# Delta-rule heads: 64 sample tokens spread over 128 slots, their two state products split into column and row groups of TensorE

### Which function is being tuned?

```python
def gated_delta_chunked(q, k, v, g, beta, state):
    '''Per token: S <- exp(g) S; S <- S + k (beta (v - S^T k))^T; o = S^T q.'''
    ...
    def step(s, inp):
        val, kc, qk_c, qd, kd, gl = inp
        u = val - jnp.einsum('bhcd,bhde->bhce', kc, s)
        o = jnp.einsum('bhcd,bhde->bhce', qd, s) + jnp.einsum('bhcj,bhje->bhce', qk_c, u)
        s = s * gl[..., None, None] + jnp.einsum('bhcd,bhce->bhde', kd, u)
        return s, o
```

### What does the change do?

The eight sample sequences are put in pairs at columns 0, 32, 64 and 96 of the third unit: 16 tokens, then 16 columns of zeros. `knm` becomes two tiles of 128 columns (first and second sequence of each pair). The keys' product is now eight products of 32 weight columns, each into its own group of 32 output partitions, two per group. `um` holds four state columns for 128 slots instead of eight; the state update is two products of 64 rows by 512 columns, one for each half of the slots, issued together at the end of the head's chain. The first of them no longer stands ahead of the second chunk's values. VectorE writes `kn`, `qn` and `vv` in two operations each instead of one, and `knm` in two copies. Once in the program, the decay projection of the third unit takes 64 products of 16 weight columns instead of 16 of 64.

```diff
-        sin, um = view(six, at, NBATCH, P), view(six, at, NBATCH, P)
+        sin, um = view(six, at, NBATCH, P), view(six, at, 4, P)
-        knm, qkd, ... = view(seven, at, NBATCH * 72), ...
+        knm, qkd, ... = view(seven, at, 2, P), ...
+        slot = sb("slot", [P, 5])
+        def slots(x):
+            return x[:, TP:TP + P].rearrange("p (q n) -> p q n", q=4)[:, :, 0:2 * TS]
+        def sampled(x):
+            return x[:, TP:TOKENS].rearrange("p (q n) -> p q n", q=4)
...
             for t in range(UNITS):
-                n = P if t < 2 else NS
                 for kt in range(KT):
-                    last = mat(ps[2][0:n, 32 * t:32 * t + 32], hT[:, kt, t * P:t * P + n], ab_w[:, 32 * kt:32 * kt + 32],
-                               start=kt == 0, stop=kt == KT - 1)
+                    for q in range(4 if t == 2 else 1):
+                        r0, n = (32 * q, 2 * TS) if t == 2 else (0, P)
+                        at_ = t * P + q * 2 * TS
+                        last = mat(ps[2][r0:r0 + n, 32 * t:32 * t + 32], hT[:, kt, at_:at_ + n], ab_w[:, 32 * kt:32 * kt + 32],
+                                   start=kt == 0, stop=kt == KT - 1, skip_group_check=t == 2)
...
-                for b in range(NBATCH):
-                    last = mat(ps[7][0:NS, 384:512], knm[:, b * NS:(b + 1) * NS], sin[:, b, :], start=b == 0, stop=b == NBATCH - 1)
+                for c in two:
+                    for q in range(4):
+                        last = mat(ps[7][32 * q:32 * q + 32, 384:512], knm[:, c, 32 * q:32 * q + 32], sin[:, 2 * q + c, :],
+                                   start=c == 0, stop=c == 1, skip_group_check=True)
                 last.then_inc(ks_done, 1)
...
-                pe.wait_ge(um_ready, h1)
-                umf = um.rearrange("p b e -> p (b e)")
-                mat(ps[6][:, :], kd[:, 2, :], umf[:, 0:512], start=True, stop=True).then_inc(sn_done, 1)
                 pe.wait_ge(r_ready, 2 * h + 2)
                 mat(ps[7][:, 0:P], tt[:, 1, :], vb[:, 1, :], start=True, stop=True).then_inc(u_done, 1)
                 fill(3)
...
                 mat(ps[4][:, P:2 * P], kd[:, 1, :], uu[:, 2, :], start=True, stop=True).then_inc(so_done, 1)
-                mat(ps[7][:, :], kd[:, 2, :], umf[:, 512:1024], start=True, stop=True).then_inc(sn_done, 1)
+                pe.wait_ge(um_ready, h1)
+                for q in two:
+                    r = slice(64 * q, 64 * q + 64)
+                    last = mat(ps[6 + q][:, :], kd[r, 2, :], um[r, :, :], start=True, stop=True)
+                last.then_inc(sn_done, 1)
...
-                st(v.tensor_tensor(kn[:, 0:TOKENS], cv[:, 1, :], nrm[:, 1, :], ALU.mult))
+                v.tensor_tensor(kn[:, 0:TP], cv[:, 1, 0:TP], nrm[:, 1, 0:TP], ALU.mult)
+                st(v.tensor_tensor(slots(kn), sampled(cv[:, 1, :]), sampled(nrm[:, 1, :]), ALU.mult))
...
-                v.tensor_copy(knm.rearrange("p (b s) -> p b s", s=72)[:, :, 0:TS],
-                              kn[:, TP:TOKENS].rearrange("p (b s) -> p b s", b=NBATCH)).then_inc(knm_ready, 1)
+                for c in two:
+                    at_ = slice(c * TS, (c + 1) * TS)
+                    last = v.tensor_copy(knm[:, c, :].rearrange("p (q n) -> p q n", q=4)[:, :, at_], slots(kn)[:, :, at_])
+                last.then_inc(knm_ready, 1)
...
-                g.tensor_tensor(um, uu[:, 1, :].unsqueeze(1).to_broadcast([P, NBATCH, P]),
-                                bm[:].unsqueeze(2).to_broadcast([P, NBATCH, P]), ALU.mult).then_inc(um_ready, 1)
+                g.tensor_tensor(um, uu[:, 1, :].unsqueeze(1).to_broadcast([P, 4, P]),
+                                slot[:, 0:4].unsqueeze(2).to_broadcast([P, 4, P]), ALU.mult).then_inc(um_ready, 1)
```

More of the change, by code:

```diff
@@ L185, in build @@
         six = ring[:, 6, :]
-        sin, um = view(six, at, NBATCH, P), view(six, at, NBATCH, P)
+        sin, um = view(six, at, NBATCH, P), view(six, at, 4, P)
         at = [0]
         seven = ring[:, 7, :]
-        knm, qkd, tt, tn = view(seven, at, NBATCH * 72), view(seven, at, UNITS, P), view(seven, at, UNITS, P), view(seven, at, UNITS, P)
+        knm, qkd, tt, tn = view(seven, at, 2, P), view(seven, at, UNITS, P), view(seven, at, UNITS, P), view(seven, at, UNITS, P)
         zs = view(seven, at, TOKENS)
@@ L657, in head @@
                 pe.wait_ge(qd_ready, h1)
-                mat(ps[5][:, 256:TOKENS], uu[:, 1, :], qkd[:, 2, 0:NS], start=True, stop=False, skip_group_check=True)
+                mat(ps[5][:, 256:TOKENS], uu[:, 1, :], qkd[:, 2, :].rearrange("p (q n) -> p q n", q=4)[:, :, 0:2 * TS], start=True, stop=False, skip_group_check=True)
                 for b in range(NBATCH):
                     c = slice(TP + b * TS, TP + (b + 1) * TS)
-                    mat(ps[5][:, c], sin[:, b, :], qn[:, c], start=False, stop=b == NBATCH - 1, skip_group_check=True)
+                    at_ = TP + 32 * (b // 2) + TS * (b % 2)
+                    mat(ps[5][:, c], sin[:, b, :], qn[:, at_:at_ + TS], start=False, stop=b == NBATCH - 1, skip_group_check=True)
                 pe.wait_ge(s1_ready, h1)
                 mat(ps[7][:, 2 * P:3 * P], kn[:, P:2 * P], s1, start=True, stop=True).then_inc(ks_done, 1)
-                pe.wait_ge(um_ready, h1)
-                umf = um.rearrange("p b e -> p (b e)")
-                mat(ps[6][:, :], kd[:, 2, :], umf[:, 0:512], start=True, stop=True).then_inc(sn_done, 1)
                 pe.wait_ge(r_ready, 2 * h + 2)
@@ L962, in _ @@
             act.wait_ge(ab_done, 1)
-            for u in range(UNITS):
-                n = P if u < 2 else NS
-                last = fn(ab[0:n, u, :], ps[2][0:n, 32 * u:32 * u + 32], ACT.Copy)
+            for u in two:
+                fn(ab[:, u, :], ps[2][:, 32 * u:32 * u + 32], ACT.Copy)
+            for q in range(4):
+                r = slice(32 * q, 32 * q + 2 * TS)
+                last = fn(ab[r, 2, :], ps[2][r, 64:96], ACT.Copy)
             last.then_inc(sp_a, 1)
@@ L1381, in _ @@
             st.wait()
-            st(v.memset(gz[NS:P, 32:48], 0.0))
+            st(v.tensor_tensor(slot[:, 0:4], bm[:, 0:4], bm[:, 4:8], ALU.add))
+            st(v.tensor_reduce(slot[:, 4:5], bm[:], AX, ALU.add))
+            st.wait()
+            st(v.tensor_scalar(gz[:, 32:48], gz[:, 32:48], slot[:, 4:5], None, ALU.mult))
             st.wait()
@@ L1396, in _ @@
             for pad in (qn, kn, vv):
-                v.memset(pad[:, TOKENS:], 0.0)
+                v.memset(pad[:, TP:], 0.0)
             v.memset(knm, 0.0)
@@ L1433, in silu @@
                 dve.wait_ge(tanh_ready, 3 * h + j + 1)
-                out_ = cv[:, j, :] if j < 2 else vv[:, 0:TOKENS]
-                v.scalar_tensor_tensor(out_, th[:, j, :], 1.0, cv[:, j, :], ALU.add, ALU.mult)\
-                    .then_inc(silu_ready if j < 2 else v_ready, 1)
+                if j < 2:
+                    v.scalar_tensor_tensor(cv[:, j, :], th[:, j, :], 1.0, cv[:, j, :], ALU.add, ALU.mult).then_inc(silu_ready, 1)
+                else:
+                    v.scalar_tensor_tensor(vv[:, 0:TP], th[:, j, 0:TP], 1.0, cv[:, j, 0:TP], ALU.add, ALU.mult)
+                    v.scalar_tensor_tensor(slots(vv), sampled(th[:, j, :]), 1.0, sampled(cv[:, j, :]), ALU.add, ALU.mult)\
+                        .then_inc(v_ready, 1)
             def guarded(h):
@@ L1455, in head @@
                     taps(nxt)
-                st(v.tensor_tensor(kn[:, 0:TOKENS], cv[:, 1, :], nrm[:, 1, :], ALU.mult))
-                v.scalar_tensor_tensor(qn[:, 0:TOKENS], cv[:, 0, :], float(P) ** -0.5, nrm[:, 0, :], ALU.mult, ALU.mult)\
+                v.tensor_tensor(kn[:, 0:TP], cv[:, 1, 0:TP], nrm[:, 1, 0:TP], ALU.mult)
+                st(v.tensor_tensor(slots(kn), sampled(cv[:, 1, :]), sampled(nrm[:, 1, :]), ALU.mult))
+                v.scalar_tensor_tensor(qn[:, 0:TP], cv[:, 0, 0:TP], float(P) ** -0.5, nrm[:, 0, 0:TP], ALU.mult, ALU.mult)
+                v.scalar_tensor_tensor(slots(qn), sampled(cv[:, 0, :]), float(P) ** -0.5, sampled(nrm[:, 0, :]), ALU.mult, ALU.mult)\
                     .then_inc(qk_ready, 1)
                 st.wait()
-                v.tensor_copy(knm.rearrange("p (b s) -> p b s", s=72)[:, :, 0:TS],
-                              kn[:, TP:TOKENS].rearrange("p (b s) -> p b s", b=NBATCH)).then_inc(knm_ready, 1)
+                for c in two:
+                    at_ = slice(c * TS, (c + 1) * TS)
+                    last = v.tensor_copy(knm[:, c, :].rearrange("p (q n) -> p q n", q=4)[:, :, at_], slots(kn)[:, :, at_])
+                last.then_inc(knm_ready, 1)
                 dve.wait_ge(rows_done, h1)
@@ L1485, in head @@
                 dve.wait_ge(ks_done, 2 * h + 1)
-                v.scalar_tensor_tensor(vb[0:NS, 2, :], ps[7][0:NS, 384:512], hs[0:NS, NBEG + 2:NBEG + 3], vb[0:NS, 2, :],
+                v.scalar_tensor_tensor(vb[:, 2, :], ps[7][:, 384:512], hs[:, NBEG + 2:NBEG + 3], vb[:, 2, :],
                                        ALU.mult, ALU.add).then_inc(r_ready, 1)
@@ L1521, in head @@
```

(7 more changed lines are left out.)

### What did one profiled run look like?

The page is one execution under the profiler, slowest core; times in us unless marked ns, Lnnn a source line. Parts: engine busy times, 40 slices in busy tenths (PEclk is TensorE's granted clock), DMA queues, the critical chain, the costliest instruction groups (busy, mean ns, idle before and its releaser), DMA issues.

```text
span 3863.1 us, 51091 instructions
## 1 busy us (share of the span) xinstructions
PE 3257.6 (84%) x18104; PEld 2218.8 (57%) x18104; DVE 1787.1 (46%) x4190; ACT 622.4 (16%) x1638; POOL 818.5 (21%) x921
## 2 busy tenths in 40 slices
PE   8989999999998899999899999978765666665564
PEld 7767777777776679999787888745410000000000
DVE  2396655555564300002633333357964444444444
ACT  1001222222221100001111111122221111111111
POOL 1000221212211000000122222223233333333332
PEclk9999999999999889999999999979855555555555
DMA  5433323333331348887699999999999999999997
GB/s 193 145 132 116 113 90 107 113 105 108 107 102 61 126 143 290 294 288 259 259 419 419 417 419 417 419 407 417 393 360 419 418 416 418 416 415 414 415 416 301
DMA packets 201144, 1089.73 MB, mean 282 GB/s; under 512 B 27089, under 2 KB 68945, under 8 KB 73617
## 3 DMA queue, kind: packets, MB, share of 16 engines
q0 software_dynamic: 92160, 671.13, 42.3%
q1 hardware_dynamic: 101760, 394.97, 28.7%
q10 hardware_dynamic: 7120, 22.22, 1.5%
HBM read 1056.59 MB, written 31.65 MB: 282 GB/s over the span
## 4 chain that ended last, share of the span: by engine, by line
PE 53%; DMA 30%; DVE 10%; issue 5%; ACT 1%; POOL 0%; DVEq 0%; SPq 0%; ACTq 0%; POOLq 0%
DMA branches<-in_peer_u,idx 25%; PE psum L497 24%; PE psum L561 15%; DMA ring<-in_peer_u,idx 4%; DVE branches L1801 2%; DVE branches L1354 2%; PE psum L919 1%; DVE ring L1801 1%; PE psum L634 1%; PE psum L643 1%; PE psum L640 1%; PE psum L737 1%; PE psum L338 1%; PE psum L620 1%; PE psum L710 1%
## 5 line engine op out<-in xcount | busy, mean ns | idle before, releaser
L1801 DVE CUSTOM_DVE_ANT_0 ring<-ring,psum 128x1024 f32<-128x1024 f32 x480 | 566.9, 1219 | 653.9 <-DMA ring<-in_peer_u,idx 621.0
L497 PE MATMUL psum<-hT,ring 128*128 128x128 f32 (+2 forms) x4800 | 803.4, 328 | 30.2 <-DMA ring<-in_w_glu 11.7
L497 PEld LDWEIGHTS psum<-hT,ring 128*128 128x128 f32 x4800 | 719.9, 196 | 106.6 <-issue 32.7
L902 PE MATMUL psum<-shared,selb 24*128 24x512 bf16 x1280 | 306.9, 524 | 457.1 <-DVE dots L1801 453.9
L902 PEld LDWEIGHTS psum<-shared,selb 24*128 24x128 bf16 x1280 | 57.1, 96 | 1028.0 <-DVE dots L1801 939.8
L561 PE MATMUL psum<-hT,ring 128*128 128x320 f32 x2112 | 625.1, 435 | 9.6 <-DMA ring<-in_w_att 7.9
L561 PEld LDWEIGHTS psum<-hT,ring 128*128 128x128 f32 x2112 | 381.6, 191 | 142.2 <-issue 14.5
L1214 ACT ACTIVATE ge<-dots 128x1 f32<-128x1 f32 x320 | 94.4, 295 | 1507.8 <-DVE dots L1801 1507.8
L1801 DVE CUSTOM_DVE_ANT_0 branches<-branches,psum 128x1024 f32<-128x1024 f32 x160 | 189.0, 1219 | 250.9 <-DMA branches<-in_peer_u,idx 250.5
L497 PE MATMUL psum<-branches,ring 128*128 128x128 f32 (+1 forms) x2048 | 295.6, 303 | 6.2 <-ACT shared L1150 6.2
L497 PEld LDWEIGHTS psum<-branches,ring 128*128 128x128 f32 x2048 | 286.1, 192 | 9.9 <-issue 9.9
(11 more groups left out here) (387 smaller groups left out, 3323.4 us busy)
## 6 DMA issues: line engine op xcount, KB each, us to landing
ring<-in_w_merge SPq DMA_DIRECT2D x160, 1024.0 KB, 5.1
ring<-in_w_head SPq DMA_DIRECT2D x64, 1024.0 KB, 4.8
ring<-in_w_outp SPq DMA_DIRECT2D x32, 1024.0 KB, 7.0
ring<-in_w_pq SPq DMA_DIRECT2D x32, 1024.0 KB, 8.9
ring<-in_w_att SPq DMA_DIRECT2D x24, 1024.0 KB, 4.9
ring<-in_w_mem SPq DMA_DIRECT2D x16, 1024.0 KB, 4.7
ring<-in_w_glu SPq DMA_DIRECT2D x16, 1024.0 KB, 7.9
out_qkv_out<-ring ACTq DMA_DIRECT2D x16, 520.5 KB
```

The lines of the kernel that those rows point to most:

```text
L497: last = mat(out, ring[:, j, (k0 + kt) * P:(k0 + kt + 1) * P], src[:, kt, :], start=kt == 0, stop=kt == kts - 1)
L902: last = mat(ps[q][:, :], selb[32 * q:32 * q + 24, j, :], hb[32 * q:32 * q + 24, g_, :], start=True, stop=True)
L1801: v.tensor_tensor_reduce(out=u, in0=u, in1=x, scale=1.0, scalar=0.0, op0=ALU.mult, op1=ALU.add, accum_out=dots[:, g_, j, half_:half_ + 1]) ...
```

### How fast was the old version?

| | |
|---|---|
| median of 3 runs | 3865.18 us (3860.28 to 3868.9) |
| the profiled execution | 3864.85 us, its span 3863.1 us |
| granted TensorE clock, mean over the span | 0.838 |
| PE busy | 3257.6 us (84%), 18104 matmul records |
| DVE busy | 1787.1 us (46%) |
| POOL busy | 818.5 us (21%) |
| ACT busy | 622.4 us (16%) |
| chain that ended last | PE 53%, DMA 30%, DVE 10%, issue 5%, ACT 1% |

### Faster or slower?

Change in run time: -0.24%.

The changed kernel takes 3856.76 us (median of 16 runs, 3849.22 to 3863.15), the kernel before 3867.39 us (median of 16, 3859.45 to 3872.48). The ratio is 0.9976, with a 95% interval of 0.9968 to 0.9985: 10.6 us, or 0.24%, faster. The two profiled executions differ by less, 3864.85 and 3862.14 us.

What follows compares the result with a forecast made beforehand. The prediction took TensorE's stream in the head loop as the bound. Its terms, -19 us for the keys' product, +3 for switching and +4 for the decay projection, summed to -12 us: 3853 us, between 3842 and 3864.

Steps and rivals of the forecast that it cites:

- TensorE sets the pace in the head loop: Head loop: TensorE hardly waits, projection pieces fill every gap, so whatever leaves its stream shortens the span.
- The keys' product gives 1.1 to 1.3 us a head, since column groups run four at a time: Keys' product in each head: falls to 0.5 to 0.8 us with four groups, about 19 us less in 16 heads.
- The first product of the state update filled a wait, so taking it out gives nothing: Before the second chunk's values: that product fills TensorE's wait for VectorE; removed, the time becomes idle, gaining next to nothing.
- Three microseconds for switching to the row groups, and nothing for the wait: State update at head's end: overlapping pair costs about its second product's former cost, plus 3 us switching; emptied wait gives nothing.
- The prediction's sign for this: Expert stage, taken as evidence for the state update's pair: row groups there overlap about twofold.
- Four microseconds for the 96 added records of the decay projection: Third unit's decay projection: 96 added short records cost at most 10 us, an estimated 4 us with narrower weights.
- VectorE's extra small operations fit into its wait for TensorE: VectorE in each head: about half a microsecond of extra operations fits into its 1.01 us wait.
- The sum: Whole kernel: -19 us keys' product, +3 switching, +4 decay projection, giving -12 us.
- The way to the other side, that no groups overlap, with 3883 us: Rival: keys' product keeps its length, pair adds 0.86 us a head, projection 4 us; slower had chance 0.09.

### Why was the prediction right in its sum, and which steps missed?

The prediction was 3853 us, 12 us below the kernel before; 10.6 us were measured. The main cause of the gain is the keys' product in four column groups: it takes 1.32 us less in each of the 16 heads, and with this part of the change alone the kernel took 3844.44 us beside 3867.99, 23.5 us less. The state update in row groups gives about half of that back: it leaves TensorE idle for 0.44 us in each head, and around the end of that idle time the granted clock fell to half in eight of the fifteen heads that were compared, which cost 1.66 us each.

**TensorE sets the pace in the head loop: right.** It is busy in the whole stretch of the heads before the change, and 1.32 us taken from its stream shortened each head from 56.49 to 55.17 us.

**The keys' product gives 1.1 to 1.3 us a head, since column groups run four at a time: right, just above the upper end, with 1.32 us.** Its sixteen records went from 1.96 to 0.64 us. The Trainium skill, page "TensorE: Matmul & The Clock Gate", section "Measured speedup vs the span model", gives 3.07 times for four tiles of 32 rows and 2.38 for three of 32 columns, both with 512 moving columns. The trace is in line with that for four tiles of 32 columns and 128 moving columns: 1.96 over 0.64 is 3.1.

**The first product of the state update filled a wait, so taking it out gives nothing: nearly right in its size, but it stopped one step early.** The prediction held that the product behind the wait starts at the same time with or without the one that was taken out. It started earlier, 0.91 us after the second chunk's key product instead of 1.17, so before the change it had stood behind the other product's stream and not only behind VectorE. But it then took 0.33 us to the next product instead of 0.22, so only 0.15 us a head was gained. Idle time remained, 0.44 us, and the prediction took it as free and did not ask what it does to the clock. Rows of the changed kernel show a granted clock of 1.00 in the wait, with TensorE streaming the eight-column products just before it, then 0.50 for three microseconds in such a head, then 1.00. These are the two levels, 1.2 and 2.4 GHz. The same page of the Trainium skill, section "What's actually happening", says that the gate chooses between these two by how busy the array has lately been; the trace agrees, in that each of the eight falls begins in that idle stretch or at most 1.1 us behind it. That the wait is the cause, and not the groups, two runs show. With the kernel before and only that product moved to the end, without any group in the head loop, the clock fell in every second head, and the kernel took 3894.02 us beside 3867.99. With the whole change and two projection pieces in the wait, the clock stayed at 1.00 in the head loop, a head took 54.7 us, and the kernel took 3836.88 us.

**Three microseconds for switching to the row groups, and nothing for the wait: right in the net.** A head of the whole change without a fall of the clock takes 55.42 us, and one with the column groups alone 55.17; 0.25 us in 15 heads is 3.8 us. It is 0.40 us for the pair (1.06 us to the next product instead of 0.86 for the single product in its place, the rest just before and behind it), less the 0.15 us at the wait. The two halves do overlap: one after the other they would take 1.72 us. The prediction's sign for this was weak: it took a ratio of 2.2 between the summed lengths and the busy time of the expert stage's row groups, but products over the full array show nearly as much in the profile of the kernel before, 4800 records of 328 ns in 803.4 us, or 1.96.

**Four microseconds for the 96 added records of the decay projection: wrong, in its sign too.** The prediction priced them as records one after the other. But the 64 products of 16 weight columns stand in four column groups as well, and run at once like the keys' product: the third unit's records took 1.91 us where they had taken 3.62, both at half clock, 1.7 us less. TensorE's next product came 1.22 us after the last of them instead of 0.60, behind six copies on ScalarE instead of three, so about 1.1 us was left as a gain. (The records of all three units together covered 13.35 us before and 11.15 after, and 12.63 with the column groups alone; there the stretch before the third unit differs too, 9.7, 9.2 and 10.7 us, by when the clock fell.)

**VectorE's extra small operations fit into its wait for TensorE: right.** That wait was 1.01 us a head before and is 1.11 after.

**The sum.** With 1.07 us less in each of 15 heads, as in those without a fall, the loop would have given 16 us. The falls took back 8 times 1.66, or 13.3 us, in the profiled execution, where the loop is only 2.5 us shorter. The medians differ by more, and they are of executions for which the number of falls is not recorded: the whole change gave 10.6 us and its column part 23.5 us, so the row part cost 12 to 13 us, and by a rough estimate from 3.8 us of switching and 1.66 us for a fall, about five heads fell in a typical run. That the prediction came near is thus partly luck: the 8 to 9 us of clock that it left out were matched by 4 us charged for a projection that became 1.1 us shorter, and by 21 us instead of 19 from the keys' product. Why the clock falls in some heads and not in others is open; the same idle time stands in the seven heads without a fall.

**The way to the other side, that no groups overlap, with 3883 us: ruled out** by the 0.64 us of the keys' product.

### What carries over to other kernels?

Work that fills a wait of TensorE is not free to remove: taking it out gained 0.15 us a head here, and the idle time cost 1.66 us in each head where the clock fell behind it. When a product is made shorter or moved, put other ready work of TensorE into the hole, here two projection pieces, which turned 10.6 us of gain into 31 us. And when products are split, look at every product that is split: a term that was added as a cost, the narrower decay projection, ran in column groups too and became shorter. Read the granted clock by short stretches, since over the whole head loop it only fell from 1.00 to 0.98.

### What was not expected of the hardware?

An idle time of 0.44 us, after 1.9 us of eight-column products, was enough for three microseconds at half clock, in every second head of one kernel and eight of fifteen of another. Eight float32 products of 32 weight and 128 moving columns in four column groups ran 3.1 times faster than eight of 64 weight columns one after the other, 0.64 us against 1.96. And 64 products of 16 weight and 32 moving columns in four column groups took 1.91 us, where 16 of 64 weight columns had taken 3.62, at half clock both times.
